# Paged attention: a page of 128 keys or values on 64 partitions, two neighbouring keys in each

**Profiler page.** One profiled execution on the slowest core, in us unless ns is written; L12 is line 12 of the kernel. 1 busy time (PEld: TensorE's weight loads), 2 busy tenths in 40 slices (PEclk: granted clock), 3 DMA queues, 4 the chain that ended last, 5 costly groups with the idle time before them and its releaser, 6 DMA issues. The chain is left out here.

```text
span 3239.4 us, 53844 instructions
## 1 busy us (share of the span) xinstructions
PE 2860.4 (88%) x17499; PEld 1456.9 (45%) x17499; DVE 1259.7 (39%) x2627; ACT 920.7 (28%) x2039; POOL 443.6 (14%) x780
## 2 busy tenths in 40 slices
PE   4999999997999988999995999449999999999930
PEld 1444444444666656666663555233333333333310
DVE  2333332325777766666763555530000000000019
ACT  1222222224666655556651111001110111111114
POOL 0000000001333322222221110000000000000015
PEclk7999999997999999999998999769999999999975
DMA  8322211107999977887876553049998576565659
GB/s 284 115 96 96 78 43 45 42 33 243 339 319 321 314 258 250 282 273 267 289 247 177 180 195 127 28 162 340 330 329 323 207 260 221 200 225 198 219 191 347
DMA packets 278949, 687.83 MB, mean 212 GB/s; under 512 B 29150, under 2 KB 30558, under 8 KB 278614
## 3 DMA queue, kind: packets, MB, share of 16 engines
q1 hardware_dynamic: 208558, 455.20, 41.1%
q0 software_dynamic: 64656, 219.07, 19.3%
q10 hardware_dynamic: 5528, 11.02, 1.0%
HBM read 604.28 MB, written 80.90 MB: 212 GB/s over the span
## 5 line engine op out<-in xcount | busy, mean ns | idle before, releaser
L472 PE MATMUL z<-w_in_sb,hT 128*128 128x512 f32 (+1 forms) x1360 | 599.8, 594 | 0.6 <-ACT hT L519 0.6
L472 PEld LDWEIGHTS z<-w_in_sb,hT 128*128 128x128 f32 (+1 forms) x1360 | 248.7, 187 | 303.2 <-issue 303.0
L1058 POOL DMA_DIRECT2D v_ring<-cache_v x512 | 277.5, 542 | 708.9 <-issue 591.6
L2128 PE MATMUL e_gu<-wg,xT 128*64 128x512 f32 x1312 | 293.8, 601 | 15.4 <-DMA wg<-w_exp_gate 14.8
L2156 PE MATMUL e_y<-wd,ehT 128*64 128x512 f32 x1312 | 294.0, 601 | 14.4 <-DMA wd<-w_exp_down 14.4
L2128 PE MATMUL e_gu<-wu,xT 128*64 128x512 f32 x1312 | 291.8, 598 | 7.9 <-DMA wu<-w_exp_up 7.9
L1136 PE MATMUL ps_turned<-ident,k_ring 128*128 128x128 f32 x2048 | 283.9, 281 | 4.2 <-DMA k_ring<-cache_k 2.7
L1136 PEld LDWEIGHTS ps_turned<-ident,k_ring 128*128 128x128 f32 x2048 | 229.6, 143 | 90.2 <-issue 78.8
L1241 ACT ACTIVATE kTs<-ps_turned 128x512 f32<-128x512 f32 x384 | 219.6, 600 | 146.8 <-PE ps_turned L1136 143.9
L2199 DVE TENSOR_TENSOR hh<-e_gu,sg 128x512 f32<-128x512 f32 x41 | 28.4, 692 | 582.3 <-PE e_gu L2128 582.3
L1268 ACT ACTIVATE p_probs<-p_scores,neg_chunk_max 128x512 f32<-128x512 f32 (+3 forms) x320 | 196.6, 623 | 58.8 <-DVE neg_chunk_max L1395 55.6
(11 more groups left out here) (330 smaller groups left out, 3091.4 us busy)
## 6 DMA issues: line engine op xcount, KB each, us to landing
v_ring<-cache_v POOLq DMA_DIRECT2D x512, 256.0 KB, 4.4
k_ring<-cache_k SPq DMA_DIRECT2D x512, 256.0 KB, 4.4
wg<-w_exp_gate SPq DMA_DIRECT2D x33, 2048.0 KB, 10.1
wu<-w_exp_up SPq DMA_DIRECT2D x33, 2048.0 KB, 11.5
wd<-w_exp_down SPq DMA_DIRECT2D x33, 2048.0 KB, 9.5
scratch_y<-y SPq DMA_DIRECT2D x41, 512.0 KB, 9.3
V<-w_ada SPq DMA_DIRECT2D x10, 2048.0 KB, 7.8
w_in_sb<-w_in SPq DMA_DIRECT2D x5, 2048.0 KB, 17.9
```

The source lines that it names most:

```text
L472: last = pe.matmul(z[0:R, c, :], hT[:, k, 0:R], w[:, k, c * 512:(c + 1) * 512], start=(k == 0), stop=(k == KD - 1))
L1058: eng.dma_start(ring[:, u, j, :], cache[0, ds(page, 1)].rearrange(layout)).then_inc(arrived[u], 16)
L2128: last = pe.matmul(ps_gu[rows, n, :], xT[:, k, rows], w[:, s, k, :], start=(k == 0), stop=(k == KD - 1), skip_group_check=True)
```

**Starting point.**

| what | value |
|---|---|
| median time, 3 runs | 3239.38 us (3231.38 to 3240.3) |
| the profiled execution: own time, span | 3240.96 us, 3239.4 us |
| granted TensorE clock, mean | 0.942 |
| TensorE matmuls, busy | 2860.4 us (88%) |
| VectorE, ScalarE, GpSimd, busy | 1259.7, 920.7, 443.6 us |
| page loads, keys and values | 512 each, 256.0 KB each |
| DMA over the whole span | 687.83 MB, mean 212 GB/s |

**Computes.**

```python
k_past = cache_k[l][page_table].reshape(n_dec, -1, N_HEADS_A, 2, DK)
v_past = cache_v[l][page_table].reshape(n_dec, -1, N_HEADS_A, DV)
...
def diff_attn_sample(q, k_new, v_new, k_past, v_past, lam):
    ...
    s_past = jnp.einsum('bqhmd,bkhmd->bhmqk', q, k_past, preferred_element_type=jnp.float32) * scale
    s_new = jnp.einsum('bqhmd,bkhmd->bhmqk', q, k_new, preferred_element_type=jnp.float32) * scale
    ...
    p = jax.nn.softmax(jnp.concatenate([s_past, s_new], axis=-1), axis=-1)
    a = (p[:, :, 0] - lam * p[:, :, 1]).astype(v_new.dtype)
    return (jnp.einsum('bhqk,bkhe->bqhe', a[..., :n_past], v_past)
            + jnp.einsum('bhqk,bkhe->bqhe', a[..., n_past:], v_new))
```

**Patch.** Keys `2p` and `2p + 1` of a page now lie side by side in partition `p` of 64 partitions, 4 KB in each, where key `p` lay in partition `p` of 128, 2 KB in each. Page `j` of a step goes to partitions 0 to 63 for even `j` and 64 to 127 for odd `j`; the two keys of a partition take slots 0 and 1 of the ring for pages 0 and 1, slots 2 and 3 for pages 2 and 3. So two pages still fill two slots of all 128 partitions. Keys and values are laid out alike, and everything that reads the rings is the same instruction as before.

```diff
+PAGE_ROWS = 2
...
         def pages(eng, cache, layout, ring, n, u, arrived):
             for j in range(PS):
                 page = eng.value_load(table[0:1, ds(n * PS + j, 1)], min_val=0, max_val=cache.shape[1] - 1)
-                eng.dma_start(ring[:, u, j, :], cache[0, ds(page, 1)].rearrange(layout)).then_inc(arrived[u], 16)
+                part, slot = j % PAGE_ROWS, j // PAGE_ROWS * PAGE_ROWS
+                eng.dma_start(ring[part * P // PAGE_ROWS:(part + 1) * P // PAGE_ROWS, u, slot:slot + PAGE_ROWS, :],
+                              cache[0, ds(page, 1)].rearrange(layout, r=PAGE_ROWS)).then_inc(arrived[u], 16)
...
-                    pages(sp, io["cache_k"], "o p h m d -> p (o h m d)", k_ring, n, n % K_RING, k_in)
+                    pages(sp, io["cache_k"], "o (p r) h m d -> p (o r) (h m d)", k_ring, n, n % K_RING, k_in)
...
-                    pages(pool, io["cache_v"], "o p h e -> p (o h e)", v_ring, n, u, v_in)
+                    pages(pool, io["cache_v"], "o (p r) h e -> p (o r) (h e)", v_ring, n, u, v_in)
```

**Estimate beforehand.** TensorE was taken to bound the attention stage, with the DMA engines close behind. Landing 1.1 us longer, times 64, makes 70 us, less some 15 us of slack: +55 us, so 3295 us, range 3210 to 3400.

**Outcome.** The edit cost 6.6% of the run time.

The changed kernel takes 3452.64 us (3442.58 to 3457.95) where the kernel before takes 3238.38 us on the same chips: slower by 214 us, a ratio of 1.0662 (95% interval 1.0632 to 1.0692).

What follows compares the result with a forecast made beforehand.

Steps and rivals of the forecast that it cites:

- TensorE bounds the stage, with the DMA engines close behind: Attention stage: TensorE is busy 99.07 of 100 us in one stretch, at a DMA share of 0.94 and 327 GB/s.
- TensorE work, bytes and issues stay; only the landing moves: Attention stage: the change leaves TensorE work, bytes and number of issues alone and moves only the time pages take to land.
- The landing goes from 4.4 to about 5.5 us: Page loads in the attention stage: each lands 1.1 us later, which times 64 makes 70 us.
- key and value pages often meet in the same half: Attention stage: pages in flight share a half, so the narrower target costs more than the longer pieces save.
- the upper bound, 7.5 us: Page loads: the price of the new load shape is bounded by the landings seen, 2.8 to 7.5 us.
- Each microsecond of landing costs up to 64 us: Value ring: a microsecond more or less of landing is worth up to 64 us, somewhat less where steps are spread out.
- a loop of eight page issues, the last landing and its matmuls: Value ring: a pair of steps takes 14.8 us, from issues 9.3 us, last landing 4.4 us and matmuls 1.08 us.
- slack absorbs some 15 us: Attention stage: some 15 us of the 70 us from later landings is absorbed, leaving +55 us.
- The longer pieces save something: Page loads: half as many, longer pieces save landing time, but less than the narrower target costs.
- at best, with halves that don't hinder each other: Strongest rival: halves fill in turn, pieces land about 0.5 us sooner, 30 us of waits return, 3210 us; chance of faster 0.22.

**Why the prediction was right in direction and too small.**

The main cause: each page goes to 64 neighbouring partitions, and into such a half the DMA engines deliver less. In the attention stage of the changed kernel they moved 234 GB/s at a DMA share of 0.99, where they moved 285 GB/s at 0.85 in the kernel before. The stage has 279 MB to move either way; at 234 GB/s that takes 1193 us instead of 978, and the kernel takes 3452.64 us instead of 3238.38. With the same two neighbouring keys in each of 64 partitions, but every second partition of all 128 instead of one half, the kernel took 3238.61 us, the time of the kernel before. With halves and the old pieces of 2 KB it took 3446.34 us. So the half makes the whole loss; the length of the pieces makes none of it that shows, and neither does the slower issue on SyncE (477 ns instead of 338), which was 483 ns with every second partition.

- *TensorE bounds the stage, with the DMA engines close behind.* Right for the kernel before: 909.78 of 978 us busy at a DMA share of 0.85. The change turned the two round.
- *TensorE work, bytes and issues stay; only the landing moves.* Right in instructions and bytes, and the issues of values stay 1.15 us apart. But TensorE's matmuls took 62.3 us longer in all: with more idle time between them, the mean granted clock fell from 0.97 of the full 2.4 GHz to 0.91. The prediction had no term for that; it had put the loss down to waiting alone. TensorE's idle time grew by 152.7 us.
- *The landing goes from 4.4 to about 5.5 us, since key and value pages often meet in the same half.* This is the step that failed, in its size and in its reason. The landing went to 8.0 us, so the added 1.1 us should have been 3.6; even the upper bound, 7.5 us, was the longest landing of loads over all 128 partitions, and says nothing of narrower ones. Nor does the trace show that the meeting costs anything. Take the oldest page under way on each queue as the one that is being moved, and leave out the first microsecond after each issue: in the trace of the changed kernel the rate is 239 GB/s while the key page and the value page go to the same half (471 us in all), and 243 GB/s while they go to different halves (498 us). A better check was a rate: the stage's 279 MB in 978 us need 285 GB/s. If the narrower target can't take that, the loads queue, and the landing is set by the queue and not by one page's own transfer.
- *Each microsecond of landing costs up to 64 us, by a loop of eight page issues, the last landing and its matmuls for each of the 64 pairs of steps; slack absorbs some 15 us.* With the measured landing this gives 3.6 x 64 = 230 us, less 15, near the measured 214. That is no proof of the loop, and the 15 us are shown by no row. With keys alone in halves the values landed 2.6 us later, which gives 151 us, and the kernel lost 176; with values alone in halves 2.8 us, which gives 164, and it lost 155: near, but in the wrong order. With three steps of values and two of keys in the rings, the waits for values fell from 176.5 to 0.9 us, and the kernel in halves took 3538.38 us, 259 us more than the same rings without halves, with 235.0 us of waits for keys instead. So the value ring is where the shortage shows, not what makes it. That the shortage is one of rate rests on the full DMA share at 234 GB/s.
- *The longer pieces save something; at best, with halves that don't hinder each other, the kernel gets 30 us faster.* Not seen: 3446.34 us with 2 KB pieces in halves, 3452.64 with 4 KB; 3236.37 with 2 KB over all partitions, 3238.61 with 4 KB over every second one. Both differences lie within the scatter of the runs. And the pieces, half as many by the prediction, became fewer for the keys alone: their queue went from 208558 to 175790 packets, that of the values had 64656 before and after.

The Trainium skill's page "SBUF — State Buffer", section "Door 1: The DMA port swizzle", says that partitions 0 to 63 reach 8 of 16 DMA ports, with about 218 GB/s as the limit. An estimate from it for a single half at a time is 279 MB / 218 GB/s = 1280 us for the stage; the trace has 1193 us at 234 GB/s, a little above that limit, and not much more while the two queues filled different halves (243 GB/s). By its port formula every second partition reaches all 16 ports; the run with every second partition agrees, at 328 GB/s.

What stays open: no run shows the ports themselves, nor why two different halves at once bring hardly more than one. Nor is it settled why a queue in halves slows the other one: with keys alone in halves, the unchanged value pages landed in 7.0 instead of 4.4 us. With it open, it is not explained either why the costs don't add: keys alone in halves cost 176 us, values alone 155 us, both 214 us. Rings that are deeper for both queues were not tried.

**What to carry to other kernels.**

A load that fills half of the partitions is not the same load with longer pieces: compare the rate that the stage needs (bytes over time) with the rate into the narrower target before asking what latency costs. If a layout needs 64 partitions per load, take every second one of all 128; here that cost nothing. When several queues share the DMA engines, look for a full DMA share at a lower GB/s: here that told a slow target from a late issue. Giving the ring of the values a third step, at the cost of one of the keys, did not mend it.

**What the runs showed of the hardware that was not expected.**

- Halving the width of one queue's loads costs most of what halving both does: 245 GB/s with keys alone, 249 with values alone, 237 with both, against 288 in the same 900 us of the kernel before:

```profile
800.00:1700.00 900.00, 850.44 (x9113) 578.22 (x9112) 621.01 (x1509) 536.17 (x1408) 257.65 (x475) 0.98 0.86 288
```

- Loads of two queues into different halves went hardly faster than into the same half: 243 against 239 GB/s in the changed kernel, by the oldest page under way on each queue.
- The issue of a load on SyncE depends on its shape: 338 ns for 128 rows of 2 KB, 477 ns for 64 rows of 4 KB, 599 ns for 64 rows of two 2 KB pieces. On GpSimd these were 537, 515 and 598 ns.
